# Down product by output columns in the expert passes of 257 to 304 rows

### What is the reference?

```python
def moe(hn, router_w, router_b, w_gate_up, b_gate_up, w_down, b_down):
    t = hn.reshape(B * L, D)
    top_val, top_idx = lax.top_k(logits, TOP_K)          # 4 of 32
    gates = jax.nn.softmax(top_val, axis=-1)
    xs = t[tok]                                          # rows sorted by expert
    gu = lax.ragged_dot(xs, w_gate_up, group_sizes) + b_gate_up[e_sorted]
    gate = jnp.minimum(gu[:, :D_FF], SWIGLU_LIMIT)
    up = jnp.clip(gu[:, D_FF:], -SWIGLU_LIMIT, SWIGLU_LIMIT)
    act = gate * jax.nn.sigmoid(SWIGLU_ALPHA * gate) * (up + 1.0)
    y = lax.ragged_dot(act, w_down, group_sizes) + b_down[e_sorted]
    y = y * gates.reshape(-1)[order][:, None].astype(y.dtype)
    out = jax.ops.segment_sum(y, tok, num_segments=n_tok)
```

### What was edited?

Passes of 272, 288 and 304 columns get a body of their own (`COLUMNS`). There the weights are stationary also in the down product: for each of 8 slices of 128 output columns, 24 matmuls with as many moving columns as the pass is wide leave y transposed in PSUM. ScalarE copies it to `yT`, TensorE turns it back in three transposes into a bank of `gu_ps` that is free then, and VectorE multiplies by the gates into `y_rows`. `y_rows` becomes one tensor, and the count of `y_ready` and `dn_ready` goes by 8 for each pass. ScalarE, VectorE and GpSimd have three loops in place of two; in the new one their operations on the activation are 304 wide. Wider and narrower passes compute as before. In an earlier stage `w_loaded` has one semaphore for each step of loads in place of one for each load.

```diff
+COLUMNS = 304
+THICK = sum(width > COLUMNS for width in WIDTHS)
...
-        w_loaded = [sem(f"w_loaded{kk}") for kk in range(KD)]
+        W_STEPS = [[], [0], [1, 2], [3, 4], [5, 6], [7]]
+        w_loaded = {}
+        for step in W_STEPS[1:]:
+            w_loaded.update(dict.fromkeys(step, sem(f"w_loaded{step[0]}")))
...
         def groups(eng, engine, body):
+            thick = class_end(k, eng, THICK - 1)
             wide = class_end(k, eng, WIDE - 1)
             total = class_end(k, eng, CLASSES - 1)
-            with nc.Fori(0, wide, engines=[engine], hint_back_edge=True) as p:
+            with nc.Fori(0, thick, engines=[engine], hint_back_edge=True) as p:
                 body(p, PT, PASS)
+            with nc.Fori(thick, wide, engines=[engine], hint_back_edge=True) as p:
+                body(p, PT, COLUMNS)
             with nc.Fori(wide, total, engines=[engine], hint_back_edge=True) as p:
                 body(p, 2, 2 * P)
...
 # GpSimd
-                        pool.wait_ge(y_ready, p * FULL + (FULL + 2 if t + 1 == tiles else tiles + t + 3))
+                        pool.wait_ge(y_ready, p * DOWN + (DOWN + 2 if width == COLUMNS or t + 1 == tiles
+                                                          else tiles + t + 3))
...
 # ScalarE
+                    if width == COLUMNS:
+                        for i in range(DOWN):
+                            act.wait_ge(dn_ready, p * DOWN + (i + 1))
+                            if i >= 2:
+                                act.wait_ge(y_turned, p * DOWN + (i - 1))
+                            nc.scalar.activation(yT[i % 2][:, 0:width], dn_ps[:, i % 2, 0:width], ACT.Copy) \
+                              .then_inc(yT_copied, 1)
+                            if i + 2 < FULL:
+                                x_high(p + 1, i + 2, tiles)
+                            if i % 4 < 2:
+                                high(p + 1, i // 4, i % 4, DOWN // 2)
+                        return
...
 # TensorE, in gate_up
+                            if f == 1:
+                                pe.wait_ge(y_ready, p * DOWN + 2)
...
+                def down_columns(p, i, width):
+                    of, at = (4 + i // 4) % 3, slice(i % 4 * P, i % 4 * P + P)
+                    h, lo = wh[of], wl[of]
+                    o = dn_ps[:, i % 2, 0:width]
+                    if i % 4 == 0:
+                        pe.wait_ge(low_ready, p * (2 * CHUNKS) + (2 * (4 + i // 4) + 2 + 3))
+                    pe.wait_ge(yT_copied, p * DOWN + (i + 1))
+                    for f in range(F):
+                        if i == 0:
+                            pe.wait_ge(al_ready, p * F + (f + 3))
+                        nc.tensor.matmul(o, h[:, f, at], ah[:, f, 0:width], start=f == 0, stop=False)
+                        nc.tensor.matmul(o, h[:, f, at], al[:, f, 0:width], start=False, stop=False)
+                        mm = nc.tensor.matmul(o, lo[:, f, at], ah[:, f, 0:width], start=False, stop=f == F - 1)
+                    mm.then_inc(dn_ready, 1)
+
+                def turn_y(p, i, width):
+                    pe.wait_ge(yT_copied, p * DOWN + (i + 3))
+                    if i < 2:
+                        pe.wait_ge(gu_taken, p * F + (F + 2))
+                    else:
+                        pe.wait_ge(y_ready, p * DOWN + (i + 1))
+                    for t in range(PT):
+                        rows = min(P, width - t * P)
+                        mm = nc.tensor.transpose(gu_ps[0:rows, 1, i % 2, t * P:(t + 1) * P],
+                                                 yT[i % 2][:, t * P:t * P + rows], k.ident[:, :])
+                    mm.then_inc(y_turned, 1)
...
+                    if 2 * P < width <= COLUMNS:
+                        for i in range(DOWN):
+                            if i + 1 < FULL:
+                                turn(p + 1, i + 1, tiles)
+                            down_columns(p, i, width)
+                            if i >= 1:
+                                turn_y(p, i - 1, width)
+                        turn_y(p, DOWN - 1, width)
+                        return
...
 # VectorE
+                    def scale_y(i):
+                        dve.wait_ge(y_turned, p * DOWN + (i + 1))
+                        if i == 0:
+                            dve.wait_ge(y_free, p * PT + 1)
+                            dve.wait_ge(rows_kept, p + 1)
+                        nc.vector.tensor_tensor(
+                            y_rows[:, :, i * P:(i + 1) * P],
+                            gu_ps[:, 1, i % 2, 0:PASS].rearrange("p (t c) -> p t c", c=P),
+                            kept[:, :, 1:2].bitcast(F32).to_broadcast([P, PT, P]), ALU.mult).then_inc(y_ready, 1)
+
+                    if width == COLUMNS:
+                        for i in range(DOWN):
+                            if i >= 1:
+                                scale_y(i - 1)
+                            if i + 2 < FULL:
+                                x_low(p + 1, i + 2, tiles)
+                            if i % 4 < 2:
+                                low(p + 1, i // 4, i % 4)
+                        scale_y(DOWN - 1)
+                        return
```

More of the change, by code:

```diff
@@ L1001, in route @@
         mv_ps = ctx.enter_context(nc.psum_tensor("route_mv_ps", [P, 512], F32))
-        w_loaded = [sem(f"w_loaded{kk}") for kk in range(KD)]
+        W_STEPS = [[], [0], [1, 2], [3, 4], [5, 6], [7]]
+        w_loaded = {}
+        for step in W_STEPS[1:]:
+            w_loaded.update(dict.fromkeys(step, sem(f"w_loaded{step[0]}")))
+        w_parts = {kk: 16 * sum(N_KV if other < GROUP else 1 for step in W_STEPS if kk in step for other in step)
+                   for kk in range(KD)}
         w_high_ready = sem("w_high_ready")
@@ L1056, in route @@
         w_conv = a["w_out"][0, ATTN:].rearrange("(c p) n -> c p n", p=P)
-        W_STEPS = [[], [0], [1, 2], [3, 4], [5, 6], [7]]
         b_low = slice(2 * EXPERTS, 3 * EXPERTS)
@@ L1216, in weight_high @@
                         if kk % 2 == 0:
-                            act.wait_ge(w_loaded[kk], 32 if kk < GROUP else 16)
+                            act.wait_ge(w_loaded[kk], w_parts[kk])
                             nc.scalar.activation(w_high[:, kk, :], w_raw[kk][:, :], ACT.Copy).then_inc(w_high_ready, 1)
@@ L1433, in weight_parts @@
                         if kk % 2 == 1:
-                            dve.wait_ge(w_loaded[kk], 32 if kk < GROUP else 16)
+                            dve.wait_ge(w_loaded[kk], w_parts[kk])
                             nc.vector.tensor_copy(w_high[:, kk, :], w_raw[kk][:, :]).then_inc(w_high_odd, 1)
@@ L1616, in experts @@
     FULL = 2 * PT
+    DOWN = D // P
     with ExitStack() as ctx:
@@ L1641, in experts @@
         sg = two("sg", [P, PASS])
-        y_rows = [sb(f"y_rows{t}", [P, D]) for t in range(PT)]
+        y_rows = sb("y_rows", [P, PT, D])
+        yT = two("yT", [P, PASS])
         bias_gu = k.bias_gu
@@ L1667, in experts @@
         dn_ready = sem("dn_ready")
+        yT_copied = sem("yT_copied")
+        y_turned = sem("y_turned")
         y_ready = sem("y_ready")
@@ L1677, in step, with down_step @@
             return 1 if q + 1 < 2 * tiles else 1 + FULL - 2 * tiles
+        def down_step(q, tiles):
+            return 1 if q + 1 < 2 * tiles else 1 + DOWN - 2 * tiles
         def groups(eng, engine, body):
+            thick = class_end(k, eng, THICK - 1)
             wide = class_end(k, eng, WIDE - 1)
             total = class_end(k, eng, CLASSES - 1)
-            with nc.Fori(0, wide, engines=[engine], hint_back_edge=True) as p:
+            with nc.Fori(0, thick, engines=[engine], hint_back_edge=True) as p:
                 body(p, PT, PASS)
+            with nc.Fori(thick, wide, engines=[engine], hint_back_edge=True) as p:
+                body(p, PT, COLUMNS)
             with nc.Fori(wide, total, engines=[engine], hint_back_edge=True) as p:
@@ L1772, in body @@
                     for t in range(tiles):
-                        pool.wait_ge(y_ready, p * FULL + (FULL + 2 if t + 1 == tiles else tiles + t + 3))
+                        pool.wait_ge(y_ready, p * DOWN + (DOWN + 2 if width == COLUMNS or t + 1 == tiles
+                                                          else tiles + t + 3))
                         pool.sem_inc(gather_begun, 1)
                         pool.indirect_dma_start(k.out[0], bass.IndirectOffsetOnAxis(ap=kept[:, t, 0:1], axis=0),
-                                                y_rows[t][:, :], None, compute_op=ALU.add).then_inc(y_stored[t], 16)
+                                                y_rows[:, t, :], None, compute_op=ALU.add).then_inc(y_stored[t], 16)
                         if t >= 1:
@@ L1797, in high @@
                     elif not isinstance(p, int) and c == 1:
-                        act.wait_ge(dn_ready, (p - 1) * FULL + tiles)
+                        act.wait_ge(dn_ready, (p - 1) * DOWN + tiles)
                     of = (2 * c + part) % 3
@@ L1814, in _ @@
```

(20 more changed lines are left out.)

### What does the profiler show before the change?

The page is one execution under the profiler, slowest core; times in us unless marked ns, Lnnn a source line. Parts: engine busy times, 40 slices in busy tenths (PEclk is TensorE's granted clock), DMA queues, the critical chain, the costliest instruction groups (busy, mean ns, idle before and its releaser), DMA issues.

```text
span 3572.2 us, 61467 instructions
## 1 busy us (share of the span) xinstructions
PE 3444.2 (96%) x22018; PEld 3063.9 (86%) x22018; DVE 2285.4 (64%) x3068; ACT 1628.6 (46%) x2336; POOL 859.0 (24%) x817
## 2 busy tenths in 40 slices
PE   8999989979949999999999999999999999999998
PEld 6777766668838999999999999899999999999997
DVE  2389988657755555555556666566666676676775
ACT  2222269856623333343444444444444454454454
POOL 0000034324422222222222232212222322322222
PEclk9999989989969999999999999999999999999999
DMA  3000000032224555555556666566667667667666
GB/s 114 24 18 24 1 25 0 1 101 101 96 87 152 165 165 160 166 169 170 172 180 184 187 192 194 176 212 211 212 199 236 215 214 237 215 214 233 216 217 192
DMA packets 385384, 539.82 MB, mean 151 GB/s; under 512 B 22386, under 2 KB 288627, under 8 KB 385236
## 3 DMA queue, kind: packets, MB, share of 16 engines
q1 hardware_dynamic: 356516, 454.56, 38.6%
q0 software_dynamic: 25712, 82.50, 10.0%
q10 hardware_dynamic: 3040, 1.14, 0.2%
HBM read 478.74 MB, written 59.38 MB: 151 GB/s over the span
## 4 chain that ended last, share of the span: by engine, by line
PE 69%; DMA 0%; issue 0%; DVE 0%; ACT 0%; POOLq 0%; POOL 0%; ACTq 0%
PE experts_gu_ps L1887 15%; PE experts_gu_ps L1886 15%; PE experts_gu_ps L1888 15%; PE experts_dn_ps L1902 8%; PE experts_dn_ps L1900 8%; PE experts_dn_ps L1901 8%; PE experts_xt_ps L1865 2%; DMA experts_xs<-hn_rows,experts_index 0%; DMA experts_index<-slot_list 0%; DVE experts_wl L1934 0%; ACT experts_wh L1801 0%; POOL experts_xs L1738 0%; POOLq L1594 0%; POOLq L1602 0%; DVE experts_xl L1942 0%
## 5 line engine op out<-in xcount | busy, mean ns | idle before, releaser
L1886 PE MATMUL experts_gu_ps<-experts_xh,experts_wh 128*128 128x256 f32 (+12 forms) x4096 | 1185.7, 289 | 4.6 <-issue 3.0
L1887 PE MATMUL experts_gu_ps<-experts_xl,experts_wh 128*128 128x256 f32 (+12 forms) x4096 | 1186.3, 290 | 0.0
L1888 PE MATMUL experts_gu_ps<-experts_xh,experts_wl 128*128 128x256 f32 (+12 forms) x4096 | 1185.5, 289 | 0.0
L1934 DVE TENSOR_TENSOR experts_wl<-experts_raw,experts_wh 128x2048 fp32r<-128x2048 f32 x388 | 1012.1, 2616 | 193.4 <-ACT experts_wh L1801 193.4
L1886 PEld LDWEIGHTS experts_gu_ps<-experts_xh,experts_wh 128*128 128x128 f32 x4096 | 779.9, 190 | 6.6 <-issue 5.4
L1887 PEld LDWEIGHTS experts_gu_ps<-experts_xl,experts_wh 128*128 128x128 f32 x4096 | 780.2, 190 | 1.2
L1888 PEld LDWEIGHTS experts_gu_ps<-experts_xh,experts_wl 128*128 128x128 f32 x4096 | 779.8, 190 | 0.0
L1801 ACT ACTIVATE experts_wh<-experts_raw 128x2048 fp32r<-128x2048 f32 x388 | 740.3, 1908 | 9.7 <-DMA experts_raw<-in_w_gate_up 9.5
L1968 DVE TENSOR_SCALAR experts_g_act<-experts_gu_ps,bias_gu 128x256 f32<-128x256 f32 (+1 forms) x256 | 137.9, 539 | 633.0 <-PE experts_gu_ps L1888 633.0
L1830 ACT ACTIVATE experts_sg<-experts_g_act 128x256 f32<-128x256 f32 (+1 forms) x256 | 118.3, 462 | 860.0 <-DVE experts_g_act L1968 860.0
L1900 PE MATMUL experts_dn_ps<-experts_wh,experts_ah 128*128 128x512 f32 x1232 | 491.4, 399 | 0.0
(11 more groups left out here) (248 smaller groups left out, 3820.4 us busy)
## 6 DMA issues: line engine op xcount, KB each, us to landing
experts_raw<-in_w_gate_up SPq DMA_DIRECT2D x520, 512.0 KB, 4.4
experts_raw<-in_w_down SPq DMA_DIRECT2D x256, 512.0 KB, 4.7
project_x_rows<-in_x SPq DMA_DIRECT2D x16, 512.0 KB, 3.6
route_x_t<-in_x SPq DMA_DIRECT2D x16, 512.0 KB, 4.1
hn_rows<-route_hn SPq DMA_DIRECT2D x16, 512.0 KB, 2.9
out<-route_h2b SPq DMA_DIRECT2D x16, 512.0 KB, 2.6
project_w_in<-in_w_in SPq DMA_DIRECT2D x8, 896.0 KB, 8.8
hn_rows<-attend_zeros SPq DMA_DIRECT2D x3, 512.0 KB
```

What stands on the lines that cost most here:

```text
L1886: nc.tensor.matmul(o, h[:, kk, at], xh[:, kk, 0:width], start=kk == 0, stop=False)
L1887: nc.tensor.matmul(o, h[:, kk, at], xl[:, kk, 0:width], start=False, stop=False)
L1888: mm = nc.tensor.matmul(o, lo[:, kk, at], xh[:, kk, 0:width], start=False, stop=kk == KD - 1)
L1934: nc.vector.tensor_tensor(wl[c % 3][:, ks, :], raw[(2 * c + part) % 3][:, :, :], wh[c % 3][:, ks, :].bitcast(F32), ALU.subtract) \
```

### What were the times without the change?

| | us |
|---|---|
| time, median of 3 | 3570.72 (3570.52 to 3572.58) |
| the profiled execution's own time | 3573.76 |
| its span | 3572.2 |
| TensorE busy | 3444.2 (96%) |
| VectorE busy | 2285.4 (64%) |
| ScalarE busy | 1628.6 (46%) |
| GpSimd busy | 859.0 (24%) |
| mean granted clock, share of full | 0.979 |

### Did it help?

Faster: a run takes 0.52% less time than it did.

| | before | changed |
|---|---|---|
| time, median | 3570.72 us (3569.53 to 3572.58, 5 runs) | 3552.5 us (3552.0 to 3553.35, 5 runs) |
| span of the profiled execution | 3572.2 us | 3550.5 us |
| TensorE busy | 3444.2 us | 3417.6 us |

The ratio is 0.9948, with a 95% interval of 0.9936 to 0.9959: 18.2 us less, forecast were 22.

A forecast was written before the change was run, and what follows sets the result against it. TensorE was taken as the bound. Six passes gain 3.4, 4.6 or 5.7 us each, about 28 us, less 6 us given back: -22 us, so 3549 us, range 3541 to 3560.

The forecast's parts named there:

- The price of a new matmul: Down product of the six changed passes: 192 added matmuls at gate/up pace, 0.138, 0.132 and 0.126 us each.
- What a group start costs: New down product on TensorE: eight group starts of 0.2 us, 1.6 us added a pass.
- What is removed: Old down product on TensorE: 144 matmuls of 512 columns, 34.1 us busy, gone from each of six passes.
- The turns back with the wait for ScalarE's last copy: TensorE, each changed pass: 24 turns of 0.11 us, 2.6 us, plus about 0.7 us waiting for ScalarE's copy at the end.
- The wait for the last slice of the activation: First down group of a changed pass: comes sooner to that slice; with ScalarE's copy 1 us a pass given back.
- The scatters run under the next gate/up product: End of each changed pass: all scatters stand there and run under the following gate/up product; no cost counted.
- The way to a slower end: Six changed passes: VectorE falls behind, holds TensorE 6 us more than counted in each, about 3585 us; chance of slower 0.03.

### Why was the prediction right, and where its terms were off?

The forecast was 22 us less, 3549 us within 3541 to 3560. Measured were 18.2 us less, 3552.5 us, inside the range.

**The main cause.** In the passes of 272 to 304 rows, 192 matmuls as wide as the pass replace 144 matmuls of 512 columns, on the engine that is always busy. That moves 52,224 to 58,368 columns in place of 73,728, and the down stage of a pass falls from 34.7 us to between 30.4 and 33.1 us: 18.7 us over the six passes. The next gate/up stages give back 1.5 us of it. That leaves 17.2 us by the traces; the medians differ by 18.2 us, and the 1 us between is less than the spread of the runs. With only the column product taken out of the changed kernel, and all else kept, every one of these stages was 34.7 us long again and the time was 3573.8 us, beside 3571.15 us of the kernel before. With the column product used in all thirteen passes of over 256 rows the time was 3574.7 us: at 320 columns a stage is as long in either form (34.65 against 34.73 us, where the next pass has the same width), at 384, where both forms move 73,728 columns, it takes 39.8 us in place of 34.7. So it is the number of columns that decides, not which operand stands still.

**The price of a new matmul, taken from the gate/up product at the same width: right.** 0.138, 0.132 and 0.126 us were forecast. Groups of 24 took 3.41, 3.25 and 3.09 us with the block's start, 0.142, 0.135 and 0.129 us each. The Trainium skill, *TensorE: Matmul & The Clock Gate*, section "Back-to-back issue gap", gives N/2.4 + 2.5 ns as the gap of an isolated matmul of N columns at the full clock, and says that it over-counts for a stream of matmuls at large N. An estimate by that formula is 216 ns for 512 columns and 129 ns for 304. The traces show 227 to 229 ns and 138 ns in streams at a granted clock of 1.00, 5 to 7% more and not less, and the measurement decides.

**What a group start costs: counted too high.** 0.2 us for each of eight groups were added. The measured group of 3.41 us is only 0.1 us longer than 24 times 0.138 us. That made the new stage 0.8 to 0.9 us shorter a pass than reckoned at 304 and 288 columns, and 1.0 us at 272, 5.7 us in all.

**What is removed: counted 0.8 us a pass too high.** The busy time of the down window, 34.1 us, was taken for the time that the product takes. It counts the modelled length of each last matmul, 0.39 us, while the transposes behind it start 0.24 us after it. Between starts, a stage of 34.7 us less 1.4 us for the transposes of x leaves 33.3 us. That error of 4.8 us in all and the one before nearly cancel, which is luck. The Trainium skill, *Trainium Kernel Development and Optimization*, section "Performance Expectations", warns that matmul busy time is a bad metric for the distance to the roofline, because matmuls are pipelined. 34.1 against 33.3 us here is busy time misleading in the same way.

**The turns back with the wait for ScalarE's last copy: 3.3 us a pass forecast, 3.2 measured, and 3.8 where the width changes.** Without the transposes the time was 3534.7 us, 17.8 us less, and the down stages were 3.5 and 4.1 us shorter in the 304 passes, as the groups between them ran a little shorter too. The turns themselves are as cheap as thought (0.33 us for three, 0.25 without the turns of x behind them). ScalarE's copy takes 0.42 us, not the 0.7 us that was read from its wider evictions of before, but the way out of the pass has more in it: its last two blocks of turns take 1.46 us up to the next gate/up matmul, with 0.2 us of "issue". Where the next pass has another width they take 2.07 us, as TensorE then stands on "issue" for up to 0.8 us. Nothing in the forecast stood for that, 0.6 us at three places.

**The wait for the last slice of the activation: the mechanism was named, its size was off; this is the term that missed most without another to cancel it.** The forecast gave it what 0.7 us of ScalarE's copy left of 1 us a pass, 0.3 us, 1.8 us in all. It is 0.64, 0.80 and 0.96 us at 304, 288 and 272 columns, 4.96 us in all. The faster the group runs, the longer it waits, since its end is fixed by the chain through VectorE, ScalarE and GpSimd: the first group took 4.05 us at each width. With nine matmuls of the second group put ahead of the last slice the wait vanished, and the kernel took 3550.0 us, 2.5 us less. In the second 272 pass ScalarE's copy of the result, queued behind a weight split that waited 4.28 us for its load, then held TensorE instead.

**"The scatters run under the next gate/up product": nearly.** All three of a pass now start at its end, where the kernel before had one left at that point. GpSimd's first product of a pass waits until a scatter has landed. In the second 272 pass it began 8.3 us behind the first gate/up matmul in the kernel before (2104.17), and 15.2 us behind it in the changed one (2094.87):

```profile
2112.49 1.01 POOL L1751 TENSOR_TENSOR experts_sg<-experts_g_act,experts_sg 128x384 f32<-128x384 f32 x1 [5.07 <-DMA out<-experts_y_rows,experts_kept]
```

```profile
2110.09 1.63 POOL L1768 TENSOR_TENSOR experts_sg<-experts_g_act,experts_sg 128x304 f32<-128x304 f32 x2 [5.01 <-DMA out<-experts_y_rows,experts_kept]
```

VectorE stood 2.73 us for it in the changed kernel, and not at all in the kernel before:

```profile
2107.77 0.53 DVE L2046 TENSOR_SCALAR experts_u_act<-experts_gu_ps,bias_gu 128x304 f32<-128x304 f32 x1
2111.02 1.03 DVE L2053 SCALAR_TENSOR_TENSOR experts_u_act<-experts_u_act,experts_sg 128x304 f32<-128x304 f32 x1 [2.73 <-POOL experts_sg L1768]
2111.97 2.28 DVE L2009 TENSOR_TENSOR experts_wl<-experts_raw,experts_wh 128x2048 fp32r<-128x2048 f32 x1
```

The weight split behind it came late, and that gate/up stage took 49.27 in place of 48.92 us. Of these 0.35 us, 0.25 us lie where TensorE needs the third piece of the weights; in the third 272 stage it is 0.3 us and in the first of 256 columns 0.6 us. The other 0.1 us is paid by all six stages behind a changed pass, at their first matmul, behind the stop on the way out, and has nothing to do with scatters: without the transposes, and so without that stop, the gate/up stages of 304 and 288 columns took their old times. With only the column product taken out VectorE did not stand for GpSimd there and the stage took 48.92 us. So the late weights come with the new form; that it is through the scatters is read from the rows above, no run moved them alone.

**The sum of the steps.** Over six passes the removed product was put 4.8 us too high and the group starts 5.7 us too high, in opposite directions. The wait for the last slice was put 3.2 us too low and the way out of the pass about 1 us too low, and the 1.5 us in the gate/up stages were not counted. Those last three make 5.7 us, about the way from the terms' own sum, 22.5 us less before rounding, to the 17.2 us of the traces. The total was near in part by luck.

**The way to a slower end, VectorE holding TensorE for 6 us a pass, did not come.** TensorE waited for VectorE only for the activation's last slice, where the longest wait had 0.5 us of idle time, once 0.3 us for weights, and once 1.6 us for x, which the kernel before does too.

### What carries over to other kernels?

Where TensorE is the bound, choose the form of a product by the columns it moves, with the pace measured at the width in question, and add the fixed price of a change of form: here 3.5 to 4.1 us a pass to turn the result back, which puts the break-even at 320 of 384 columns. That was measured with the work on the activation 384 columns wide, which alone made the 304 passes 0.8 us longer, so with that work cut to the width it may lie a little higher; this was not tried. Speeding up the first group of a stage only helps as far as its last operand is there: time the chain that makes it and put independent work, here nine matmuls of the next group, ahead of it. Measure stages between starts, not by busy time.

### What was not expected of the hardware?

A loop change of TensorE can show as a stop by "issue". The kernel before had one of 3.04 us in its traced execution, at the change from 272 to 256 columns, and none at its other changes of width in the expert passes. The changed kernel, where TensorE waits for other engines just ahead of the change, stopped 0.8 us at the change from 272 to 256. What sets this length was not tried.

After the 3.04 us stop the granted clock fell from 1.00 (2.4 GHz) to 0.79 as the mean of 8 us, so partly at the lower level of 1.2 GHz. After the stop of 0.82 us it stayed at 1.00. The rows are of before and of changed, in the first 256 gate/up stage (length, busy time of PE, PEld, DVE, ACT and POOL, then the granted clock, DMA share, GB/s), with two matmuls of before on either side of the fall:

```profile
2274.00:2282.00 8.00, 7.42 (x49) 7.42 (x50) 0.00 (x0) 0.00 (x0) 0.63 (x1) 0.79 0.42 70
```

```profile
2254.00:2262.00 8.00, 7.18 (x61) 7.18 (x61) 1.43 (x3) 0.50 (x2) 3.20 (x2) 1.00 0.76 151
```

```profile
2275.75 0.28 PE L1886 MATMUL experts_gu_ps<-experts_xh,experts_wh 128*128 128x256 f32 x1
...
2276.22 0.42 PE L1886 MATMUL experts_gu_ps<-experts_xh,experts_wh 128*128 128x256 f32 x1
```

For 3.3 us the same matmuls came every 0.21 us in place of every 0.12 us.
